# Unit 0 without its side work, a spread gather of the overflow tiles, and squares added on VectorE

### What does this kernel compute?

```python
mix = jnp.concatenate([rms_norm(att, attn_out_g[l]), rms_norm(ssm, ssm_out_g[l])], axis=-1) @ w_o[l]
x = layer_norm(ALPHA * x + mix, ln1_g[l], ln1_b[l])
ffn = moe(x, ...)
x = layer_norm(ALPHA * x + ffn, ln2_g[l], ln2_b[l])
...
def rms_norm(x, g):
    return xf * lax.rsqrt(jnp.mean(xf * xf, axis=-1, keepdims=True) + EPS) * g
...
# moe, for each token t and each expert e
h = jax.nn.silu(x @ w_gate[e]) * (x @ w_up[e])
routed = sum over e of (h * gates[t, e]) @ w_down[e]      # gates: the best 8 of 64, else 0
shared = (jax.nn.silu(x @ ws_gate) * (x @ ws_up)) @ ws_down
```

### What was edited?

The squares of attention and state-space outputs are added over their four blocks on VectorE, and TensorE sums one block in place of four; it does so behind the first quarter of the projection. ScalarE squares the second ahead of its table load of the root. Unit 0 keeps only the tables between its products; they lie in other PSUM banks (0 and 1 in place of 7), VectorE reads them behind the unit's turn, and unit 1 takes the shared turn and the first part of the gather of group 1. The hidden layer of the shared expert moves to another place in the on-chip buffer. The gather of the first overflow unit goes into units 22 and 23; the loop gathers for the unit after it, in three pieces: in the middle of its up product, behind its turn, and behind its down product, also in its last turn.

```diff
-        hs = area(keep, 16896, TB, FF)
+        hs = area(keep, 12288, TB, FF)
...
@@ ScalarE
-            load_table(ACT.Sqrt)
-            act.wait_ge(S["sums"], 3)
-            f(stat[:, 10:12], ps[:, 6, 0:TB], ACT.Sqrt, bias=C["eps"]).then_inc(S["roots"], 1)
             act.wait_ge(S["ssm_ready"], 1)
             f(ssq.rearrange("p m t -> p (m t)"), ssm.rearrange("p m t -> p (m t)"), ACT.Square,
-              scale=SSM ** -0.5).then_inc(S["ssq_sb"], 1)
+              scale=SSM ** -0.5).then_inc(S["asq_sb"], 1)
+            load_table(ACT.Sqrt)
             act.wait_ge(S["sums"], 4)
+            f(stat[:, 10:12], ps[:, 6, 0:TB], ACT.Sqrt, bias=C["eps"]).then_inc(S["roots"], 1)
             f(stat[:, 12:14], ps[:, 6, 4:4 + TB], ACT.Sqrt, bias=C["eps"]).then_inc(S["roots"], 1)
...
@@ VectorE
+            def add_squares(squares):
+
+                step(tt2(squares[:, 0:2, :], squares[:, 0:2, :], squares[:, 2:4, :], ALU.add))
+                tt2(squares[:, 0, :], squares[:, 0, :], squares[:, 1, :], ALU.add).then_inc(S["squares_added"], 1)
+
             for m in range(4):
+                if m == 2:
+                    dve.wait_ge(S["asq_sb"], 2)
+                    add_squares(asq)
                 dve.wait_ge(S["glu_sig"], m + 1)
...
             tt2(ssm, sig, yT, ALU.mult).then_inc(S["ssm_ready"], 1)
+            dve.wait_ge(S["asq_sb"], 3)
+            add_squares(ssq)
...
             for i in range(STATIC):
-                pair(i, i % 2, i % 2, i - 1, i - 2, (lambda: next_one_hots(i // GP)) if i % GP == GP - 1 else None)
+                pair(i, i % 2, i % 2, i - 1, i - 2,
+                     over_tables if i == 0 else (lambda: next_one_hots(i // GP)) if i % GP == GP - 1 else None,
+                     shared_transposed if i == 1 else None)
...
@@ TensorE
             def square_sums(col, squares, done):
                 for b in range(TB):
-                    for m in range(4):
-                        last = mm(ps[:, 6, col + b:col + b + 1], squares[:, m, blk(b)], ones[:, 0:1],
-                                  start=(m == 0), stop=(m == 3))
+                    last = mm(ps[:, 6, col + b:col + b + 1], squares[:, 0, blk(b)], ones[:, 0:1])
                 last.then_inc(S[done], 1)
...
             pe.wait_ge(S["attg_ready"], 4)
-            pe.wait_ge(S["asq_sb"], 2)
-            square_sums(0, asq, "sums")
             pe.wait_ge(S["ld_wo"], 32)
             project(0, 0)
-            pe.wait_ge(S["ssq_sb"], 1)
+            pe.wait_ge(S["squares_added"], 1)
+            square_sums(0, asq, "sums")
+            pe.wait_ge(S["squares_added"], 2)
             square_sums(4, ssq, "sums")
...
                 if early:
                     if i == 0:
                         tables()
+                    else:
                         shared_turned()
-                    beside()
+                        beside()
                 else:
                     combine_before()
 
-                if isinstance(i, int) and i == 0:
-                    pe.wait_ge(S["over_ready"], 2)
...
             def beside(i):
                 n, m = i // GP, i % GP
-                if n < GROUPS - 1:
+                if i == 1:
+                    part(1, 1, 0)
+                if i and n < GROUPS - 1:
                     part(n + 1, (n + 1) % 2, m)
+                if n == GROUPS - 1:
+                    over_part(0, m, range(4 * m, 4 * m + 4))
...
             with pe.Fori(0, over) as j:
-                over_part(j, 0)
-                over_part(j, 1)
                 unit(j + STATIC, 1, [(e % RING, j + (e // RING + 1)) for e in (TURN, TURN, TURN + 1, TURN + 1)],
-                     2 * j + (2 * GP * GROUPS + 1), lambda k: xg(0, k, 0), lambda: None,
-                     lambda: combine(j + (STATIC - 1), 1))
+                     2 * j + (2 * GP * GROUPS + 2), lambda k: xg(0, k, 0), lambda: over_part(j + 1, 0, (0, 1)),
+                     lambda: combine(j + (STATIC - 1), 1), lambda: over_part(j + 1, 0, (2,)))
+                over_part(j + 1, 0, (3,))
+                over_part(j + 1, 1, range(4, 8))
```

More of the change, by code:

```diff
@@ L348, in build @@
             sc_ps smax p_sb p_norm pT_ps pT_sb pv_ps attg_ready asq_sb
-            y_ps yg yT_ps yT_sb glu_ps glu_sig ssmg_ready ssm_ready ssq_sb xr_done mix_a mix_ps
+            y_ps yg yT_ps yT_sb glu_ps glu_sig ssmg_ready ssm_ready squares_added xr_done mix_a mix_ps
             x1_ready x_hi_ready x_lo_ready chosen
@@ L772, in gather_behind @@
                 n, m = i // GP, i % GP
-                if n < GROUPS - 1:
+                if i == 1:
+                    part(1, 1, 0)
+                if i and n < GROUPS - 1:
                     part(n + 1, (n + 1) % 2, m)
+                if n == GROUPS - 1:
+                    over_part(0, m)
             shared_silu(0)
@@ L799, in _ @@
                 act.wait_ge(S["act"], for_sqrt)
+                over_part(j + 1, 0)
+                over_part(j + 1, 1)
             act.wait_ge(S["y_lo"], 2 * over + 2 * STATIC)
@@ L1153, in over_one_hot @@
                 tt2(pm[:, 0, :, 0:QUAD, :], slots(1), unit_cols(ru, j + STATIC), ALU.is_equal).then_inc(S["onehot"], 1)
-            one_hots(1, 1)
             for b in range(TB):
@@ L1163, in _ @@
             dve.wait_ge(S["tab_ps"], 1)
-            step(tt2(ex(2, 4), C["level"][0:E], ps[0:E, 7, 130:131].to_broadcast([E, 4]), ALU.add))
+            step(tt2(ex(2, 4), C["level"][0:E], ps[0:E, 1, 0:1].to_broadcast([E, 4]), ALU.add))
             step(tt2(ex(2, 4), ex(2, 4), ex(0, 4), ALU.mult))
@@ L1177, in _, with over_tables, pair @@
             stt(ex(8), ex(7), -FAR, ex(8), ALU.mult, ALU.add).then_inc(S["rt_sb"], 1)
[L1178 to L1191, removed]
+            one_hots(1, 1)
+            def over_tables():
+                dve.wait_ge(S["tab_ps"], 2)
+                both = lambda at: ps[:, 0, at:at + TB * XU].rearrange("p (b j) -> p b j", b=TB).unsqueeze(3
+                                                                       ).to_broadcast([P, TB, XU, 2])
+                halves = lambda t: t[:, :, TILES:COLS].rearrange("p b (j u) -> p b j u", u=2)
+                step(tt2(halves(ru), both(0), C["parts"].unsqueeze(1).unsqueeze(1).to_broadcast([P, TB, XU, 2]), ALU.add))
+                step(nc.vector.tensor_copy(halves(gu), both(TB * XU)))
+                nc.vector.tensor_copy(ids[:, E:NU], ps[0:1, 0, 2 * TB * XU:2 * TB * XU + XU]).then_inc(S["over_ready"], 1)
+                step(ts(ev[0:1, 9, 0:1], ps[0:1, 1, 1:2], 0.5, 1.25, ALU.mult, ALU.add))
+                step(ts(ev[0:1, 9, 0:1], ev[0:1, 9, 0:1], ROUND, ROUND, ALU.add, ALU.subtract))
+                nc.vector.tensor_copy(cnt[:, 0:1], ev[0:1, 9, 0:1]).then_inc(S["over_ready"], 1)
+                dve.wait_ge(S["over_ready"], 2)
+            def pair(i, b, turned, hb_read, one_read, then=None, between=None):
                 dve.wait_ge(S["silu"], i + 1)
@@ L1194, in pair @@
                 tt2(hb[:, b], sg[:, b], ps[:, 6, FF:2 * FF], ALU.mult).then_inc(S["h_ready"], 1)
+                if between:
+                    between()
                 dve.wait_ge(S["tps"], i + 1)
@@ L1551, in shared_down, with gather_bank @@
                        start=False, stop=False, skip_group_check=True)
-            def gather_bank(bank, cols, ks, hot):
+            def gather_bank(bank, cols, ks, hot, full=True):
                 for k in ks:
@@ L1559, in gather_bank @@
                                       start=(t == 0 and x_part is x_hi), stop=(t == TB - 1 and x_part is x_lo))
-                last.then_inc(S["gath"], 1)
+                if full:
+                    last.then_inc(S["gath"], 1)
             def part(n, buf, r):
@@ L1570, in part, with over_part @@
                     gather_bank(4 + q, lambda k: slice((k % 2) * GP * P, (k % 2 + 1) * GP * P), (k, k + 1), hot)
-            def over_part(j, q):
+            def over_part(j, q, ks):
                 pe.wait_ge(S["onehot"], j + (GROUPS + 1))
@@ L1576, in over_part @@
                 hot = pm[:, 0, :, 0:QUAD, :].rearrange("p t u s -> p t (u s)")
-                gather_bank(4 + q, lambda k: slice((k % 4) * P, (k % 4 + 1) * P), range(4 * q, 4 * q + 4), hot)
+                gather_bank(4 + q, lambda k: slice((k % 4) * P, (k % 4 + 1) * P), ks, hot, ks[-1] % 4 == 3)
             def combine(i, b):
@@ L1603, in residual, with unit @@
                                start=False, stop=False, skip_group_check=True)
-            def unit(i, b, slots, gathered, tokens, beside, combine_before):
+            def unit(i, b, slots, gathered, tokens, beside, combine_before, turned=None):
                 tile = lambda q: slice(TILE * q, TILE * (q + 1))
@@ L1612, in unit @@
                 for k in range(DK):
-                    if k == KH and not isinstance(i, int):
-                        pe.wait_ge(S["xg_sb"], gathered + 1)
                     for q, (s, loads) in enumerate(slots):
@@ L1647, in unit @@
                 last.then_inc(S["tps"], 1)
+                if turned:
```

(27 more changed lines are left out.)

### What does the profiler show before the change?

One profiled execution on the slowest core, in us unless ns is written; L12 is line 12 of the kernel. 1 busy time (PEld: TensorE's weight loads), 2 busy tenths in 40 slices (PEclk: granted clock), 3 DMA queues, 4 the chain that ended last, 5 costly groups with the idle time before them and its releaser, 6 DMA issues.

```text
span 635.3 us, 10348 instructions
## 1 busy us (share of the span) xinstructions
PE 566.3 (89%) x4202; PEld 280.5 (44%) x4202; DVE 233.2 (37%) x483; ACT 152.7 (24%) x279; POOL 21.9 (3%) x35
## 2 busy tenths in 40 slices
PE   2999978999999999999998988898898989998893
PEld 0468666646644444434443433343443333443251
DVE  5896767258743122122222220122211222212126
ACT  5466555206111111101111110011111111110032
POOL 3000000000000000000000000000000000000000
PEclk9798998999999999999999999999999999999997
DMA  8500499708989999999999999999999999999962
GB/s 317 231 1 2 50 314 427 298 0 352 385 323 384 420 427 423 426 427 427 426 425 427 425 429 427 426 424 427 428 427 426 425 425 429 426 426 426 425 275 81
DMA packets 34831, 223.71 MB, mean 352 GB/s; under 512 B 4240, under 2 KB 4560, under 8 KB 9808
## 3 DMA queue, kind: packets, MB, share of 16 engines
q1 hardware_dynamic: 34032, 221.64, 85.1%
q10 hardware_dynamic: 752, 1.41, 0.7%
HBM read 220.81 MB, written 1.05 MB: 349 GB/s over the span
## 4 chain that ended last, share of the span: by engine, by line
PE 47%; SPq 35%; DVE 5%; DMA 4%; ACT 4%; issue 4%; ACTq 1%; DVEq 0%
PE ps L1260 44%; SPq L404 23%; SPq L408 11%; DMA ring<-in_w_gate_up 4%; SPq L412 2%; ACT keep L551 2%; ACT heads L551 1%; DVE ring L829 1%; DVE keep L1196 1%; PE ps L1319 1%; PE ps L1277 1%; DVE heads L829 1%; DVE keep L1247 0%; DVE keep L1242 0%; ACT L551 0%
## 5 line engine op out<-in xcount | busy, mean ns | idle before, releaser
L1260 PE MATMUL ps<-ring,keep 128*32 128x512 f32 (+1 forms) x1400 | 231.9, 597 | 14.2 <-DVE keep L1196 7.8
L1260 PE MATMUL ps<-keep 128*32 128x512 f32 (+3 forms) x780 | 138.5, 541 | 9.3 <-DVE keep L1196 4.7
L1260 PEld LDWEIGHTS ps<-ring,keep 128*32 128x32 f32 (+1 forms) x1400 | 64.0, 114 | 114.5 <-issue 82.8
L551 ACT ACTIVATE keep<-ps 128x512 f32<-128x512 f32 (+2 forms) x82 | 40.8, 540 | 282.3 <-PE ps L1260 269.1
L829 DVE TENSOR_TENSOR keep<-keep,ps 128x256 f32<-128x256 f32 x28 | 11.7, 420 | 230.5 <-ACT keep L551 229.6
L1260 PEld LDWEIGHTS ps<-keep 128*32 128x32 f32 (+1 forms) x780 | 41.8, 121 | 63.9 <-issue 46.1
L551 ACT ACTIVATE ext<-ps,gslot 128x512 f32<-128x512 f32 x50 | 34.4, 688 | 121.0 <-PE ps L1260 121.0
L1260 PE MATMUL ps<-ring,heads 128*32 128x512 f32 (+1 forms) x264 | 57.6, 594 | 3.1 <-DMA ring<-in_w_gate_up 3.1
L1260 PEld LDWEIGHTS ps<-split 128*128 128x128 f32 x416 | 51.0, 190 | 19.1 <-issue 19.1
L1260 PE MATMUL ps<-split 128*128 128x256 f32 (+1 forms) x416 | 56.2, 288 | 0.0
L1260 PE MATMUL ps<-split,oneT 128*128 128x512 f32 x200 | 53.4, 408 | 0.8 <-DVE split L829 0.8
(11 more groups left out here) (182 smaller groups left out, 415.3 us busy)
## 6 DMA issues: line engine op xcount, KB each, us to landing
ring<-in_w_gate_up SPq DMA_DIRECT2D x88, 1024.0 KB, 25.5
ring<-in_w_down SPq DMA_DIRECT2D x44, 1024.0 KB, 26.2
keep<-in_w_gate_up SPq DMA_DIRECT2D x40, 1024.0 KB, 25.8
keep<-in_w_down SPq DMA_DIRECT2D x20, 1024.0 KB, 26.2
ring<-in_w_o SPq DMA_DIRECT2D x2, 2048.0 KB, 12.9
ring<-in_w_in SPq DMA_DIRECT2D x2, 1856.0 KB, 15.1
keep<-in_x SPq DMA_DIRECT2D x2, 512.0 KB, 6.6
ring<-in_w_glu SPq DMA_DIRECT2D x1, 1024.0 KB, 17.7
```

Source lines behind the costliest of these rows:

```text
L551: return nc.scalar.activation(out_, in_, func, **k)
L1260: return nc.tensor.matmul(o, l, r, start=start, stop=stop, **k)
```

### What were the times without the change?

| | before |
|---|---|
| median of 3 runs | 635.47 us (634.91 to 636.59) |
| the profiled execution | 637.39 us, span 635.3 us |
| TensorE matmul busy | 566.3 us (89%) |
| VectorE busy | 233.2 us (37%) |
| ScalarE busy | 152.7 us (24%) |
| HBM read | 220.81 MB, 349 GB/s over the span |

### Did it help?

The edit saved 0.73% of the run time.

| | before | after |
|---|---|---|
| median | 636.59 us (634.03 to 638.74, 9 runs) | 631.19 us (628.57 to 633.61, 9 runs) |
| the profiled execution | 637.39 us, span 635.3 us | 628.57 us, span 626.5 us |
| TensorE matmul busy | 566.3 us | 564.0 us |
| VectorE busy | 233.2 us | 235.4 us |

The ratio is 0.9927, 95% interval 0.9906 to 0.9949: 4.6 us faster (3.2 to 6.0), worked out on the 636.59 us. The spans of the two profiled executions differ by 8.8 us, which is more than the change did; that has to be taken apart first.

The account below looks back on a forecast made before the run. TensorE's chain was taken to bound the kernel up to the first expert load, the expert weights behind it. Squares 2.8 us, unit 0 0.2 us and tail about 0 gave 635.5 - 2.8 - 0.2 = 632.5 us, range 630.7 to 634.9.

Parts of the forecast that it names:

- Squares: Before the first expert load: block additions on VectorE take 2 x 1.38 = 2.76 us off TensorE's chain, without being waited for.
- Unit 0: Down loads some 3 us earlier close most of the 2.75 us hole; another opens at unit 1; 0.2 us gained.
- what unit 1 takes over: The turn and half of the gather, about 2.9 us, so unit 1's own down loads come when they came before.
- Tail: 3.79 us of overflow gather leave the place ahead of the loop; 1.1 us return in units 22 and 23; sum about 0.
- the loop's gathers for nobody: The loop's extra gather: 0.9 us in its up product, 2.4 us behind its down product, about 1 us of that in a wait.
- strongest way to the other side: Loop's weights land late: tail keeps 3.7 us, pays 3.3 us of new gathers, additions delay TensorE a microsecond: about 637.4 us.

### Why was the prediction right, and where it missed?

The kernel became 4.6 us faster (ratio 0.9927, interval 0.9906 to 0.9949), where 3.0 us were forecast. The main cause of the measured gain are the passes of TensorE that the squares no longer need: with the edits on the squares alone the kernel was 2.1 us faster (1.3 to 2.9), and in its trace the stretch from the gate products to the second quarter of the projection took 14.69 us in place of 17.37. With the squares put back and the rest of the change kept, 1.8 us of gain were left (0.5 to 3.1). Below, a gain at a unit is read from traces: the time from the start of the gate products, ahead of which nothing is changed, to VectorE's copy behind that unit's turn, less the same time before.

**Squares, forecast 2.76 us.** The step was that 24 passes of one column, at 0.107 us each with their share of the group (1.84 us for 16), leave a chain that runs on TensorE alone up to the first expert load, and that VectorE's additions would not be waited for. The trace with the squares alone shows 2.67 us until unit 9, and with the whole change the additions end 2.3 us before they are needed. Making the sums twice on TensorE slowed the kernel by 7.3 us (5.3 to 9.3), and the 6.93 us lost by unit 0 were 7.57 us at the end: that stretch does go through to the end. But with the squares alone only 1.43 us are left at the end of that one execution, behind a slow stretch of the clock in unit 10 (granted clock 0.88 and 0.78 over two windows of 5 us); that all of the 2.67 us arrive is read from the whole change, whose gain stands at 3.49 us at unit 1 and 3.50 at unit 15, and not from the time of the squares alone. The place of the sums behind the first quarter of the projection, which the change also has, gave nothing by itself: with that place and all the passes kept the kernel took 2.3 us more (0.8 to 3.9), for a reason that no trace here shows.

The start-to-start distance of these one-column passes in the kernel before is 1.71 / 16 = 0.107 us at the full clock (16 passes from 112.76 to 114.47). The Trainium skill, "TensorE: Matmul & The Clock Gate", section "LDWEIGHTS (loading the stationary operand)", puts the load of the stationary operand at its number of columns over 1.2 per ns, an estimate of 0.107 us for 128 columns. The distance in the trace agrees. By that rule the 128 stationary columns, and not the one moving column, set the time of such a pass; no run here changed their number.

**Unit 0, forecast 0.2 us.** The step was that unit 0's down loads go some 3 us earlier, and that unit 1 takes almost all of it back. Right in its mechanism: in the kernel with all but the squares unit 0's turn is 3.19 us earlier, with the whole change the dry stretch of 2.75 us of the load queue behind unit 0 closes, and another (0.71 busy from 195 to 200 us) opens ahead of unit 1's down loads. The term mis-sized is what unit 1 takes over: 2.9 us by the durations of the groups, 2.4 us by the starts (unit 1's turn comes 10.44 us plus 4.40 us behind the start of unit 0's down product, 175.95 to 190.79, before 10.44 plus 2.02, 185.88 to 198.34). A group's duration holds the end of its last pass, which overlaps with what follows. So 0.8 us are won at unit 1 and not 0.2. With the edits on unit 0 and unit 1 alone the time did not move (ratio 0.9996, 0.9980 to 1.0012), which does not contradict 0.8 us and does not show it either.

**Tail, forecast about nothing.** The step was that the overflow gather, moved into units 22 and 23, hides there by half or less, and that the loop's gathers for nobody eat up what is won. This step failed. The tail's edits alone made the kernel 1.2 us faster (0.1 to 2.4; the medians lie 0.4 us apart), and the three traces that have them (alone, with the whole change, with all but the squares) give 0.93 to 0.98 us from unit 21 to the end. The terms: of the 3.8 us of gather put into units 22 and 23, 3.2 us lie in waits for weights, which fell from 4.7 to 1.5 us, and 0.6 us show, where 1.1 were forecast. That 1.1 did not even follow from its reason: with half or less hidden, at least 1.9 us would show. Up to the turn of the overflow unit 2.7 us are won, where 3.79 less 0.9, that is 2.9, were forecast. Behind its down product 1.1 us come back, where 2.4 less 1, that is 1.4, were forecast. The forecast's own terms summed to 0.4 us of gain and were rounded down to nothing. Its strongest way to the other side is off as well: 632.5 plus 3.3 plus 1 are 636.8 us, not 637.4.

The three parts give 2.67 + 0.82 + 0.97 = 4.5 us by the traces, beside 4.6 measured. The range of 630.7 to 634.9 us held the median of 631.19 us, near its lower end: two terms put too low, by 0.6 and by about 1 us, both pulled that way.

**Not foreseen at all** was that the two profiled executions would differ by 8.8 us. Of those, 4.06 us lie ahead of the first changed instruction: the granted clock of the kernel before was 0.57 from 15 to 23 us, 0.66 from 56 to 61 and 0.66 from 100 to 105, and that of the kernel after was 1.00 in all three. In the last of them the same 32 passes took 4.55 us in one and 2.87 us in the other. The Trainium skill, "TensorE: Matmul & The Clock Gate", Part 1, says the clock is at one of two levels and that the number of products that run at the lower one differs between runs of the same kernel. The traces agree: over 102 to 104 us the granted clock of the kernel before was 0.50 and that of the kernel after 1.00, while both were busy with these products. Whoever had read the two profiles by their ends would have credited the change with twice its gain.

### What carries over to other kernels?

Where a chain runs on TensorE alone, a sum over the partition axis by a product with a column of ones is not cheap: each pass took 0.107 us here, and 24 fewer of them took 2.7 us off the chain. Add the blocks on VectorE first, behind work of TensorE that hides it. Work moved from one unit to the next gains only the difference (0.8 of 3.2 us), but work moved into units that wait for weights was five sixths free here (3.2 of 3.8 us). Compare two profiles between points that both have, and not by their spans, and size moved work by the distance of starts and not by the durations of groups.

### What did the runs show of the hardware?

- A slow stretch of the clock cost 1.7 us where TensorE was the bound: with the edits on unit 0 and unit 1 alone the granted clock was 0.62 from 181 to 184 us and 0.81 from 184 to 187, and unit 1 came 1.7 us later than in the kernel with all but the squares, which has the same edits there and no such stretch. It was 1.8 us at unit 21 (0.80 late against 1.00 early).
- In the units that wait for weights it was made good: in the kernel after, the gain falls from 3.52 us at unit 9 to 2.20 at unit 13, and is back at 3.50 at unit 15. In unit 10 of the kernel with the squares alone, right behind waits for weights of 0.7 and 1.4 us, it was made good only in part: 2.41 us of gain at the end of the second wait, 0.83 at the unit's turn, 1.43 at the end.
- 32 one-column passes in one go (each group of sums made twice) went with a fall of the clock to half for some 7 us, in an engine that was busy all the time (5.00 of 5 us), and cost 3.4 us besides their own time. A second such group, which began 9 us after the first had ended in the same execution, did not.
- Putting two groups of such passes behind each other, with no pass more, went with 2.3 us more time (0.8 to 3.9), though the one trace of it shows no loss there.
